# Expert weights in nine places of 16 KB per partition, with the features of the tokens numbered to match

## What was changed

Two blocks of 1 MB are joined to one transfer of 2 MB, with 16 KB that lie together in memory for each partition, and the 18 places of 8 KB per partition become nine of 16 KB. For the first weights, a partition then holds two neighbouring rows (256k + 2p and 256k + 2p + 1), so the tokens' features are taken with a step of two wherever they are put on partitions: in the gather of each expert, in the transposes for the router, in the router's weights and in the shift row. For the second weights, a partition holds four rows, so the eight transposes of each expert and those of the first bias take every fourth feature. A place counts as used after both halves. The last two blocks of second weights come in two pieces of 1 MB. Small tiles are moved to make room, the load of x1 comes later, and the modulation rows get a place of their own. The cut lines in the third hunk move small tiles of the router from F + 20 and F + 21 to F + 52 and F + 53.

```diff
@@ -15,8 +15,8 @@
 EPS = 1e-6
 
 HALF = CAP
-SLOTS = 18
-IN_BLOCKS, OUT_BLOCKS = 8, 4
+SLOTS = 9
+IN_BLOCKS, OUT_BLOCKS = 4, 2
 BLOCKS = IN_BLOCKS + OUT_BLOCKS
 PASS_BLOCKS = E * BLOCKS
 GROUP = 3
@@ -253,20 +253,21 @@
 
         gate_r = at("gate_r", F + 32, [P, 2, D])
         gate_a = at("gate_a", F + 40, [P, 2, D])
-        sums = [at("sums0", F + 16, [P, 2 * D]), at("sums1", F + 48, [P, 2 * D])]
+        sums = [at("sums0", F + 16, [P, 2 * D]), at("sums1", F + 56, [P, 2 * D])]
+        mods = [at("mods0", F + 48, [P, 2 * D]), sums[1]]
         oH = at("oH", 96, [P, RH * 4, SEQ], f32r)
         oL = at("oL", 112, [P, RH * 4, SEQ], f32r)
         aH = at("aH", F, [P, AH, SEQ], f32r)
         aL = at("aL", F + 8, [P, AH, SEQ], f32r)
-        yH = at("yH", F + 56, [P, KB, SEQ], f32r)
+        yH = at("yH", F + 16, [P, KB, SEQ], f32r)
         yL = at("yL", F + 24, [P, KB, SEQ], f32r)
         x1 = at("x1", F + 64, [P, 2, D])
         norm2_b = at("norm2_b", 124, [P, D])
         u2 = at("u2", F, [P, 2, D])
         uT = at("uT", F + 8, [P, KB, SEQ])
 
-        SLOT_AT = [8 * s for s in range(14)] + [F + 24, F + 32, F + 40, F + 56]
-        wx = [at(f"wx{s}", SLOT_AT[s], [P, 2048]) for s in range(SLOTS)]
+        SLOT_AT = [16 * s for s in range(7)] + [F + 16, F + 32]
+        wx = [at(f"wx{s}", SLOT_AT[s], [P, 4096]) for s in range(SLOTS)]
         xg = at("xg", 112, [P, KB, CAP])
         act_t = at("act_t", 114, [P, KB, CAP])
         spread = at("spread", 117, [P, 2, P])
@@ -280,27 +281,27 @@
         a_sb = at("a_sb", F + 8, [P, FF])
         out2 = at("out2", F + 12, [P, CW])
         up = at("up", F + 14, [P, KB, CAP])
-        gate = at("gate", F + 16, [P, KB, CAP])
-        sig = at("sig", F + 18, [P, KB, CAP])
+        gate = at("gate", F + 48, [P, KB, CAP])
+        sig = at("sig", F + 50, [P, KB, CAP])
         weighted = at("weighted", F + 24, [P, 4, CW])
-        lp = at("lp", F + 20, [P, 2, 40])
...
-        comb = at("comb", F + 21, [P, 2, E])
...
-        combT = at("combT", F + 22, [E, SEQ])
+        lp = at("lp", F + 52, [P, 2, 40])
...
+        comb = at("comb", F + 53, [P, 2, E])
...
+        combT = at("combT", F + 54, [E, SEQ])
         junk2 = at("junk2", 126, [P, CW])
         diag = at("diag", 122, [E, E])
         router_b = at("router_b", 122, [P, E], extra=128)
-        b1_rows = at("b1_rows", F + 56, [E, 2 * FF])
+        b1_rows = at("b1_rows", F + 64, [E, 2 * FF])
         b1_cols = at("b1_cols", F + 72, [P, 16, E])
 
         ident = at("ident", F + 74, [P, P])
@@ -352,6 +353,7 @@
         expl, chosen_ready, comb_ready = sem("exp_logits"), sem("chosen_ready"), sem("comb_ready")
         neg_top, rank_ready = sem("neg_top"), sem("rank_ready")
 
+        rest_in = [sem(f"rest_in{c}") for c in range(OUT_BLOCKS)]
         slot_in = [sem(f"slot_in{s}") for s in range(SLOTS)]
         block_used = sem("block_used")
         x_full, xg_ready = sem("gather_full"), sem("gather_read")
@@ -379,8 +381,8 @@
 
         FIRST_PASS = 0
         FREED = [UNIT_SLOT[n] for n in range(NPRE - 8, NPRE)]
-        PLACES = tuple([12, 13] + FREED[0:3] + [16, 15] + FREED[3:6] + [10, 11] + FREED[6:8] + [8, 9, 14, 17])
-        assert sorted(PLACES) == list(range(SLOTS))
+        PLACES = tuple([6, FREED[0] // 2, FREED[2] // 2, 8, FREED[4] // 2, 5, FREED[6] // 2, 4, 7])
+        assert sorted(PLACES) == list(range(SLOTS)) and all(FREED[n] // 2 == FREED[n + 1] // 2 for n in (0, 2, 4, 6))
         PASS_USES = [sum(1 for m in range(PASS_BLOCKS) if PLACES[m % SLOTS] == s) for s in range(SLOTS)]
 
         def block_no(u, n):
@@ -392,6 +394,10 @@
         def blocks_before(p, j):
 
             return PASS_BLOCKS * p + GROUP * BLOCKS * j
+
+        def pieces(m):
+
+            return 2 if m >= PASS_BLOCKS - OUT_BLOCKS else 1
 
         def slot_of(m):
             return PLACES[m % SLOTS]
@@ -437,9 +443,13 @@
 
             return UNIT_SLOT[UNIT_AT[("half", n)]]
 
+        def feature(k):
+
+            return slice(2 * P * (k // 2) + k % 2, 2 * P * (k // 2 + 1), 2)
+
         def mod_row(i):
 
-            return sums[i // 2][:, (i % 2) * D:(i % 2 + 1) * D]
+            return mods[i // 2][:, (i % 2) * D:(i % 2 + 1) * D]
 
         FIRST_TILE = {}
         for n_, (kind, c_, _, _) in enumerate(CHUNKS):
@@ -564,9 +574,9 @@
             sp.dma_start(decin[:, RH:2 * RH], decay_b[0:1, :].broadcast_to([P, RH])).then_inc(in_decay, 16)
             for n in range(12, NPRE):
                 load(n)
-                if UNITS[n] == ("half", 2 * CHUNK_OF[("vr", 3)]):
-
-                    full(sp, ("rT", "kr", 1, 3))
+                if UNITS[n] == ("half", 2 * CHUNK_OF[("ret_o", 2)] + 1):
+
+                    was_read(sp, ("b1", 0))
                     sp.dma_start(x1[:], x[0].rearrange("(t p) d -> p t d", p=P)).then_inc(in_x1, 16)
                 if UNITS[n] == ("half", 2 * CHUNK_OF[("gate_a", 1)] + 1):
 
@@ -576,7 +586,7 @@
                 if UNITS[n] == ("half", 2 * CHUNK_OF[("out", 0)] + 1):
 
                     full(sp, ("ret_o", 1, 3))
-                    sp.dma_start(wr_sb[:], w_router[0].rearrange("(k p) e -> p k e", p=P)).then_inc(in_late, 16)
+                    sp.dma_start(wr_sb[:].rearrange("p (k s) e -> p k s e", s=2), w_router[0].rearrange("(k p s) e -> p k s e", p=P, s=2)).then_inc(in_late, 16)
                     sp.dma_start(norm2_b[:], norm2[0:1, :].broadcast_to([P, D])).then_inc(in_norm2, 16)
                     sp.dma_start(slot_no[:], consts[:, C_SLOT:C_SLOT + P]).then_inc(in_late, 16)
                     sp.dma_start(tri[:], consts[:, C_TRI:C_TRI + P]).then_inc(in_late, 16)
@@ -590,15 +600,14 @@
                     used(sp, m - SLOTS, p, j)
                 elif not is_at(p, FIRST_PASS):
                     sp.wait_ge(block_used, PASS_BLOCKS * p)
-                elif s in (12, 13):
+                elif s == 6:
                     full(sp, ("ret_o", 1, 3))
-                elif s < 8:
-                    sp.wait_ge(*unit_released(LAST_UNIT[s]))
-                elif s == 16:
+                elif s < 4:
+                    sp.wait_ge(*unit_released(max(LAST_UNIT[2 * s], LAST_UNIT[2 * s + 1])))
+                elif s == 8:
                     sp.wait_ge(y_ready, 4)
-                elif s == 15:
                     full(sp, ("yT", 1, 1))
-                elif s in (10, 11):
+                elif s == 5:
                     sp.wait_ge(*chunk_released(len(CHUNKS) - 2))
                 else:
                     sp.wait_ge(*chunk_released(len(CHUNKS) - 1))
@@ -606,20 +615,24 @@
             def load_block(m, p, j, src):
 
                 slot_free(m, p, j)
-                if m == 12 and is_at(p, FIRST_PASS):
+                if m == 6 and is_at(p, FIRST_PASS):
                     sp.wait_ge(gates_summed, 2 * KB)
                     sp.dma_start(b2_sb[:], b2[0]).then_inc(in_b2, 16)
-                sp.dma_start(wx[slot_of(m)][:], src).then_inc(slot_in[slot_of(m)], 16)
+                n = 4096 // pieces(m)
+                sp.dma_start(wx[slot_of(m)][:, 0:n], src[:, 0:n]).then_inc(slot_in[slot_of(m)], 16)
+                if pieces(m) == 2:
+                    sp.dma_start(wx[slot_of(m)][:, n:], src[:, n:]).then_inc(rest_in[m % OUT_BLOCKS], 16)
 
             def round_(u, p, j):
                 i = u + GROUP * j
                 if u < E:
                     for k in range(IN_BLOCKS):
-                        load_block(block_no(u, k), p, j, w1[0, i, k * P:(k + 1) * P, :])
+                        load_block(block_no(u, k), p, j, w1[0, i, 2 * P * k:2 * P * (k + 1), :]
+                                   .rearrange("(p s) n -> p (s n)", s=2))
                 if u:
                     for c in range(OUT_BLOCKS):
                         load_block(block_no(u, IN_BLOCKS + c), p, j,
-                                   w2[0, i - 1, 2 * P * c:2 * P * (c + 1), :].rearrange("(p s) n -> p (s n)", s=2))
+                                   w2[0, i - 1, 4 * P * c:4 * P * (c + 1), :].rearrange("(p s) n -> p (s n)", s=4))
 
             all_rounds(sp, round_)
             with more_passes(sp) as p:
@@ -699,7 +712,7 @@
                 elif kind == "ada":
                     j = name[1]
                     full(act, name)
-                    done(act.activation(sums[j // 4][:, (j % 4) * CW:(j % 4 + 1) * CW], bank_of(name)[:], ACT.Copy))
+                    done(act.activation(mods[j // 4][:, (j % 4) * CW:(j % 4 + 1) * CW], bank_of(name)[:], ACT.Copy))
                 elif name == ("cols", 0):
                     high_rows(0)
                     split_high(2)
@@ -1452,7 +1465,7 @@
                 if name[0] == "uT":
                     _, t, j = name
                     pe.wait_ge(u_ready, 2 * t + j + 1)
-                    tile(name, lambda ps: turn(ps, [u2[:, t, (4 * j + k) * P:(4 * j + k + 1) * P] for k in range(4)]))
+                    tile(name, lambda ps: turn(ps, [u2[:, t, feature(4 * j + k)] for k in range(4)]))
                 elif name[0] == "logits":
```

(57 more changed lines are left out.)

## The program it belongs to

```python
def rms_norm(x, gain=None):
    xf = x.astype(jnp.float32)
    y = xf * lax.rsqrt(jnp.mean(xf * xf, axis=-1, keepdims=True) + EPS)
...
def moe(h, w_router, b_router, w1, b1, w2, b2):
    """top-4-of-32 clamped SwiGLU experts, softmax over the selected router logits."""
    shp = h.shape
    t = h.reshape(-1, shp[-1])
    logits = (t @ w_router).astype(jnp.float32) + b_router.astype(jnp.float32)
    top_v, top_i = lax.top_k(logits, TOP_K)
    wts = jax.nn.softmax(top_v, axis=-1)
    comb = jnp.sum(jax.nn.one_hot(top_i, N_EXPERTS, dtype=jnp.float32) * wts[..., None], axis=1)

    def expert(acc, xs):
        w1e, b1e, w2e, b2e, ce = xs
        a = t @ w1e + b1e
        gate = jnp.minimum(a[:, :EXPERT_FF], SWIGLU_LIMIT)
        up = jnp.clip(a[:, EXPERT_FF:], -SWIGLU_LIMIT, SWIGLU_LIMIT)
        out = (gate * jax.nn.sigmoid(SWIGLU_ALPHA * gate) * (up + 1)) @ w2e + b2e
        return acc + ce[:, None].astype(out.dtype) * out, None

    out, _ = lax.scan(expert, jnp.zeros_like(t), (w1, b1, w2, b2, comb.T))
    return out.reshape(shp)
...
def reference(x, c, ctx, c_ctx, ...):
...
    h = modulate(x, norm1[i], sh1, sc1)
    hc = modulate(ctx, norm1[i], sh1c, sc1c)
    qr, kr, vr, gr, qa, ka, va, gate_r, gate_a = split_in_proj(h @ w_in[i])
...
    x = x + g1 * merge_branches(o_r, gr, o_a, gate_r, gate_a, w_ret_o[i], w_attn_o[i], w_out[i])
...
    x = x + g2 * moe(modulate(x, norm2[i], sh2, sc2), w_router[i], b_router[i],
                     w_exp_in[i], b_exp_in[i], w_exp_out[i], b_exp_out[i])
    return x
```

## The kernel as it stood

| | |
|---|---|
| median of 3 runs | 1483.51 us (1476.19 to 1484.56) |
| the profiled execution | 1479.2 us, span 1477.3 us |
| TensorE matmul busy | 1424.8 us, 96% of the span |
| VectorE, ScalarE busy | 498.5 us, 367.0 us |
| moved by DMA | 491.79 MB, mean 333 GB/s |
| loads of expert weights | 384 of 1024 KB, median 25.9 us (first weights) and 26.2 us (second) from issue to landing |
| chain that ended last | PE 76%, SyncE's queue 11%, DMA 8% |
| mean granted TensorE clock | 0.989 of full speed |

### Profiler output for the unedited kernel

One profiled execution on the slowest core, in us unless ns is written; L12 is line 12 of the kernel. 1 busy time (PEld: TensorE's weight loads), 2 busy tenths in 40 slices (PEclk: granted clock), 3 DMA queues, 4 the chain that ended last, 5 costly groups with the idle time before them and its releaser, 6 DMA issues.

```text
span 1477.3 us, 18817 instructions
## 1 busy us (share of the span) xinstructions
PE 1424.8 (96%) x6950; PEld 783.0 (53%) x6950; DVE 498.5 (34%) x971; ACT 367.0 (25%) x726; POOL 65.4 (4%) x43
## 2 busy tenths in 40 slices
PE   5799999999999999999999999999999999999996
PEld 3588777877778763444444444444443443344332
DVE  3645635555577732211211211221121122112212
ACT  4554755424544321101101100110110110001100
POOL 0050032003000000000000000000000000000000
PEclk9899999999999999999999999999999999999999
DMA  9812311244668989999999999999999999999996
GB/s 357 304 57 104 124 48 68 107 169 167 216 232 293 354 348 390 422 421 421 422 422 422 422 421 422 422 422 421 422 422 422 422 422 422 421 421 422 421 421 279
DMA packets 94768, 491.79 MB, mean 333 GB/s; under 512 B 9536, under 2 KB 10176, under 8 KB 43488
## 3 DMA queue, kind: packets, MB, share of 16 engines
q1 hardware_dynamic: 94720, 491.15, 82.1%
HBM read 490.07 MB, written 1.05 MB: 332 GB/s over the span
## 4 chain that ended last, share of the span: by engine, by line
PE 76%; SPq 11%; DMA 8%; DVE 2%; issue 2%; ACT 1%; DVEq 0%; ACTq 0%
PE bank L1712 22%; PE bank L1723 11%; SPq L612 10%; PE bank L1432 8%; PE bank L1433 8%; PE bank L1434 8%; PE bank L1702 6%; DMA wx<-in_w_exp_in 6%; PE bank L1752 3%; DMA wx<-in_w_exp_out 2%; PE bank L1610 2%; PE bank L1734 2%; PE bank L1515 2%; PE bank L1586 1%; PE bank L1598 1%
## 5 line engine op out<-in xcount | busy, mean ns | idle before, releaser
L1712 PE MATMUL bank<-wx,xg 128*64 128x512 f32 x2048 | 471.8, 599 | 10.1 <-DMA wx<-in_w_exp_in 7.3
L1712 PEld LDWEIGHTS bank<-wx,xg 128*64 128x64 f32 x2048 | 138.3, 137 | 286.7 <-issue 268.8
L1723 PE MATMUL bank<-wx,act_t 128*64 128x512 f32 x1024 | 232.5, 596 | 1.1 <-DMA wx<-in_w_exp_out 1.1
L1432 PE MATMUL bank<-wh,hH 128*128 128x512 f32 x416 | 174.1, 418 | 6.2 <-DVE hL L980 6.2
L876 ACT ACTIVATE a_sb<-bank 128x512 f32<-128x512 f32 x32 | 19.1, 597 | 636.7 <-PE bank L1712 636.7
L1433 PE MATMUL bank<-wl,hH 128*128 128x512 f32 x416 | 164.5, 396 | 0.0
L1434 PE MATMUL bank<-wh,hL 128*128 128x512 f32 x416 | 164.5, 395 | 0.0
L1723 PEld LDWEIGHTS bank<-wx,act_t 128*64 128x64 f32 x1024 | 70.5, 137 | 133.7 <-issue 125.0
L1341 DVE COPY a_sb<-bank 128x512 f32<-128x512 f32 x32 | 22.1, 691 | 340.8 <-PE bank L1712 340.8
L903 DVE TENSOR_TENSOR wl<-raw,wh 128x2048 fp32r<-128x2048 f32 x54 | 122.7, 2307 | 40.9 <-ACT wh L642 40.9
L1702 PEld LDWEIGHTS bank<-onehot,u 128*128 128x128 f32 x992 | 113.1, 192 | 25.4 <-issue 25.4
(11 more groups left out here) (228 smaller groups left out, 1140.4 us busy)
## 6 DMA issues: line engine op xcount, KB each, us to landing
wx<-in_w_exp_in SPq DMA_DIRECT2D x256, 1024.0 KB, 25.9
wx<-in_w_exp_out SPq DMA_DIRECT2D x128, 1024.0 KB, 26.2
raw<-in_w_in SPq DMA_DIRECT2D x38, 1024.0 KB, 7.5
raw<-in_w_ada SPq DMA_DIRECT2D x16, 1024.0 KB, 5.0
raw<-in_w_ada SPq DMA_DIRECT2D x16, 512.0 KB, 11.3
raw<-in_w_ret_o SPq DMA_DIRECT2D x8, 1024.0 KB, 8.3
raw<-in_w_attn_o SPq DMA_DIRECT2D x4, 1024.0 KB, 8.3
raw<-in_w_out SPq DMA_DIRECT2D x4, 1024.0 KB, 7.5
```

What stands on the lines that cost most here:

```text
L1432: pe.matmul(ps[:], hi, wh[wslot][:, kk, :], start=start, stop=False)
L1712: last = pe.matmul(banks[4 + c][half * HALF:(half + 1) * HALF, :], xg[:, k, :], wx[slot_of(m)][:, half * FF + c * CW:half * FF + (c + 1) * ...
L1723: last = pe.matmul(banks[6][half * HALF:(half + 1) * HALF, :], act_t[:, 2 * c + s, :], wx[slot_of(m)][:, s * D + half * CW:s * D + (half + ...
```

## A guess before measuring

Transfers were taken to bound the kernel before, TensorE the changed one: 1466 us, plus 31 us for dearer loads, 1 us for the router's transposes and some 5 us over the span, about 1502 us, between 1472 and 1528 us.

## Timing with the edit

The edit saved 0.64% of the run time.

The changed kernel takes 1468.41 us (median of 6 runs, 1467.79 to 1474.47) beside 1480.32 us of the kernel before in the same comparison (1476.19 to 1485.26). The ratio is 0.9936, 95% interval 0.9913 to 0.996: faster by 0.4 to 0.9%. The profiled execution took 1474.47 us with a span of 1472.6 us. It is the longest of the six; the other five have spans of 1466.0 to 1467.8 us.

What follows compares the result with a forecast made beforehand.

Steps and rivals of the forecast that it cites:

- transfers end the kernel before: Expert rounds: DMA needs 29.8 us a round, TensorE 28.36 us; TensorE alone could end only some 11 us sooner.
- the rate would rise by 1 to 2%: Weight transfers: joining them halves the rows moved for the same bytes; a rate 1 to 2% higher, priced by no row.
- TensorE would set the pace after the change: Expert rounds after the change: the slightly higher transfer rate would hand the pace to TensorE.
- filling the first places in pairs: First weight places: the last of each pair comes free at the same time as before, so little is lost.
- the price of the stationary side read with a step: TensorE's expert rounds: dearer stationary loads, together 1.1 to 1.6 us a round, taken as 1.0 us over 31 rounds.
- 17 ns for each of 32 loads: Each expert's gather: loads go from 192 ns to near 209 ns with a step of two, 0.5 us a round.
- 70 to 140 ns each: Each expert's eight transposes: going from a step of two to four costs this per transpose, 0.6 to 1.1 us a round.
- The router's 16 transposes: The router's transposes: 1 us added to the forecast time.
- TensorE's floor: The whole kernel: TensorE alone could end it near 1466 us of the span, before the dearer loads are added.
- 4 to 5 us for runs over the span: Measured runs of the whole kernel: they lie some 5 us over the span, added to reach about 1502 us.
- The way to the other side: TensorE's stepped loads cost nothing extra beside the matmuls; rounds stay at 28.36 us, time about 1472 us; no separate chance.

## Review

### Why the prediction was wrong

**The main cause of the measured time.** The change turns each partition's source from two stretches of 8 KB into one of 16 KB, and this raised the rate of the weights from 422 to 429 GB/s: a round's 12.58 MB take 29.3 us and not 29.8. The kernel before ended by its transfers: TensorE's rounds of 28.36 us ate up their lead. With one eighth of the bytes left out the same kernel took 1460.99 us, where its undisturbed runs (those without a stretch of lower clock) take 1475.0 to 1477.3 us. After the change transfers are still slower than TensorE, which needs 28.56 us a round, but by 0.8 and not by 1.4 us a round; the lead lasts to the end, no wait for a transfer is left, and TensorE sets the pace. That the length of the stretch does it, and not the size of the transfers or their places, is shown: the changed kernel with transfers of 2 MB out of stretches of 8 KB had 422 GB/s, 13.0 us of waits and 1.0025 (0.9996 to 1.0053) of the time before, and with two transfers of 1 MB into each of the nine places it had 422 GB/s and 1.0023 (0.9997 to 1.0049). Undisturbed runs before and after, in the comparison of the result, are at 1476.2 to 1477.1 and 1467.8 to 1469.6 us, some 8 us apart.

**What was right.** The prediction said that transfers end the kernel before, that the rate would rise by 1 to 2% (429 / 422 is 1.7%; it called this a guess), and that TensorE would set the pace after the change. It also said that filling the first places in pairs costs little. The undisturbed runs of the two kernels above are some 3 to 4 us longer than those of the kernel before, so nine places with all that goes with them do cost something where transfers end the kernel.

**The step that failed: the price of the stationary side read with a step.** It was the term that turned a small gain into a loss: 1502 us was forecast, slower than before, and the kernel became faster. The prediction took 1.1 to 1.6 us a round, then 1.0 us, 31 us in all; measured are 28.56 - 28.36 = 0.20 us, 6.2 us in all. With the gather read contiguously again, the changed kernel's round was 28.37 us, so the gather's step is the whole of it.

- The gather was given 17 ns for each of 32 loads, from the load of the transposes with a step of two (209 ns) read as what any load with that step takes. It went from 192 to 196 ns, and the gather from 3.72 to 3.91 us. A load for an ordinary float32 product and one for a transpose are not priced alike: without a step the one takes 192 ns and the other 139.
- The eight transposes were given 70 to 140 ns each for going from a step of two to four. Their load stayed at 209 ns, and the eight went from 1.15 to 1.16 us. The 70 ns between contiguous and stepped were read rightly as the price of a step (without one, these loads took 140 ns), but the price is paid once: it was already in the kernel before, and with a step of eight the load took 193 ns. And of 70 ns, only 18 for each transpose reached the time: eight take 1.02 us without a step.
- The router's 16 transposes, from no step to two, were given 1 us. Their loads went from 140 to 209 ns, but the first eight from 0.87 to 0.95 us; all 16 cost 0.2 us more.

**TensorE's floor was set too high, by 7.5 us.** The prediction put it at 1466 us of span; the kernel with fewer bytes had 1458.5. The prediction left the tail of the kernel before, after its gather at 1411.57 us, in the floor. That tail is 1477.3 - 1411.57 = 65.7 us and holds waits for transfers; with fewer bytes it is 1458.5 - 1397.51 = 61.0 us. The remaining 2.9 us are that run's earlier start of the rounds, 603.43 and not 606.33 us. At least half of that is clock: 1.6 us of it arise between 561 and 578 us, where the kernel before was granted 0.96 and then 0.77 of the full clock and the other run 1.00.

**The sum once more.** With these terms mended it is 1458.5 + 31 x 0.20 + 0.2 = 1464.9 us of span; the median run has 1466.6, and 1.7 us stay open. The prediction added 4 to 5 us for runs over the span, but each run lies only some 1.8 us over its own; the rest is what lay between the profiled execution of the kernel before, 1479.2 us, and its median of 1483.51 us. Of the 33.6 us between 1502 and 1468.4, the step makes 24.8, the floor 7.5, the router's transposes 0.8 and this last term 2.2, less the 1.7.

**The way to the other side came nearly true.** It was named: stepped loads cost nothing beside the matmuls, the higher rate lets TensorE keep 28.36 us a round, and the time falls to about 1472 us, the edge of the range. A round cost 0.20 us more than that, but the true floor was lower, so the time fell out of the range at 1468.4 us.

**Why no more was gained.** Two limits lie within 1 to 3 us of each other again. With the gather contiguous in the changed kernel, TensorE would save 6 us, but waits for transfers of 3.7 us come back at the end and the undisturbed runs are only 1 to 2 us shorter.

The Trainium skill, in "DMA: Bandwidth & Descriptors", section "Where 436 GB/s comes from", puts the ceiling of the 16 ports at 435.2 GB/s, and the page's measured table of loads from HBM has 425 GB/s for 16 MB. The 422 and 429 GB/s here are both under the ceiling, and the 429 passes the table. As an estimate from the two measured rates alone: 8 KB on one of 16 engines takes 310.6 ns at 422 GB/s and 16 KB take 611 ns at 429 GB/s; if one stretch costs a fixed time beside one by bytes, that gives about 10 ns fixed and 436 GB/s without it. No run tests this split.

### What to carry to other kernels

Where a stream of weights keeps all DMA engines busy and loads from stretches of 8 KB, look for a numbering of rows that makes one partition's bytes a stretch of 16 KB: it gave 1.7% of rate and some 8 us of 1476 here, whereas larger transfers alone gave nothing. Before pricing such a renumbering, look at the step that it asks of the operands: two elements of float32 on the stationary side of an ordinary product cost 4 ns a load, four cost 137 ns. And take the price of a stepped load only from a load of the same kind, since a transpose and an ordinary product differ; for the floor of an engine, take the waits out of the tail too.

### What the runs showed of the hardware

A float32 load of the stationary side for an ordinary product takes 192 ns contiguously, 196 ns with a step of two elements (8 bytes), 329 ns with four and 335 ns with eight. The load for a transpose takes 140 ns contiguously, 209 ns with two or four and 193 ns with eight. The Trainium skill, in "SBUF — State Buffer", in the note on cachelines, speaks of lines of 16 bytes, of which two hits are needed for full speed. The jump between 8 and 16 bytes in the ordinary load agrees with that; the note's "4 fp32" as a free stride doesn't agree with the 329 ns, and the transposes fit neither, with 69 ns more at a step of 8 bytes and no jump from 8 to 16.

Slow loads came with a second cost. With the step of four, TensorE was granted its full clock before the gather, and means of 0.81 and 0.65 during the 7.66 us of narrow matmuls behind slow loads and in the 5.55 us after it. The loads took 329 ns at either clock, so the lower clock cost its time behind the gather, where the next 16 matmuls took 5.54 and not 3.58 us. The Trainium skill, in "TensorE: Matmul & The Clock Gate", section "Part 1: The HAM clock gate (the "warmup" mystery)", has a gate between two rates that follows how busy the array has been. The trace agrees on the two rates, with 1.00 up to 1029.30 us and 0.50 from 1030.50 us on; what in the slow gather made the clock fall, no run separates, as loads also fill nearly all of the usual gather (3.85 of 3.92 us), which kept a clock of 1.00.
